# Expert rows weighted and gated as they leave PSUM, and gathers that add into the residual stream

## Chip, cores and metric

The kernel runs on one core of a Trainium2 chip, as one launch. The metric is the device time of an execution in microseconds; the time before is the median of three runs. One further execution was recorded by the profiler, and all rows below come from it. Everything is fp32; a matrix product of fp32 numbers that passes through a projection is made as three products of rounded parts (a high and a low part of each side).

## The reference

The model has two layers over 256 latent tokens and 256 context tokens of width 1024. Each layer has a part with three token mixers and a part with experts; only the second is touched. The second layer has no context output, so its expert part works on the 256 latent tokens alone.

```
h2 = modln(x, g_ffn, sh_f, sc_f)                       # per stream: latent, context
lg, le = router logits of 4 groups and 4 x 8 experts
gi = argmax(lg);  top_v, top_i = top_k(le of group gi, 2)
wts = softmax(lg)[gi] * softmax(top_v)                 # 2 weights per token
y   = (silu(h2 @ w_g[e]) * (h2 @ w_u[e])) @ w_d[e]     # for both experts e of the token
x   = x + gt_f * (wts[0] * y[e0] + wts[1] * y[e1])     # gt_f: one gate row per stream
```

There are 32 experts of inner width 256. After the second layer the latent stream passes a final RMSNorm and is the output.

## The kernel before

Tokens lie on the 128 partitions: X holds four tiles of 128 tokens (two latent, two context) by 1024, and stays on the chip through both layers. Weights pass through a ring of six 1 MB slots. SP issues their loads in one fixed order (`weight_stream`), each as soon as the instruction that last read the slot is done; at the start of layer 1 it first waits, in the SP block, until all gathers of layer 0 have landed (`got_in`). There is no planner: each engine has its own program, and semaphores tie them together.

A layer runs: input projection, attention, branch merge, output projection, norm, routing, experts, combine. The projections split each weight chunk on ScalarE into a high part (`split_w`, L1407) and on VectorE into a low part (L1743); the products are at L891.

Routing gives each token two slots. Slot numbers come from VectorE (`place`, `slots_u` at L2030): expert e owns 64 slots from 64e on, and tokens beyond 64 go to overflow blocks. The weights of a token's two experts come from `weights` (L1956 to L1960). TensorE waits for `slots_ready`, then spreads the gate rows over the partitions, and ScalarE copies them to `gate_bc` (`unspread`, L1318): one row for latent tokens, one for context tokens.

Experts go in 16 pairs; a pair fills 128 rows. Two pairs form a quad, whose 256 rows TensorE picks out of the tokens by a 0/1 table that VectorE builds (`select`, L1965 and L1971; product L1114; copy out of PSUM `take_xT`, L2053). Then per pair: gate and up products (L1122), Silu on ScalarE (L1517), product on VectorE (`take_hid`), turn (L1128), down product (L1136) into two PSUM banks, and the copy of these 128x1024 values by ScalarE (`store_y`, L1527) into one of two buffers, from which ScalarE's queue stores them to a table in HBM, `expert_rows` (L1529). The middle pairs run in a hardware loop of four pairs a turn. Overflow blocks follow in `spill`, in a branch taken only if there are any.

After the last store POOL gathers each token's two rows from the table by `slots_u` (`combine`, L794): 8 gathers of 128 rows of 4 KB in layer 0, 4 in layer 1, both rows of a tile one after the other. For each tile ScalarE multiplies the second row by its weight (`weigh`, L1583); VectorE multiplies the first and adds (L2132), multiplies by the gate row (L2136) and adds to X (L2140). In layer 0 the norm of layer 1 follows tile by tile (`square`, `scale_x`); in layer 1 the final norm and the output store.

POOL also runs, in layer 0 once `slots_ready` is there, the small loads and the strip loads for layer 1 (`small_loads` at L585, `load_rev` at L594), ahead of the gathers.

Of the kernel before, what the change touches and what calls it, by code (L numbers as in the profile page):

```python
# [274 lines left out]
def program(nc, t, out):  # L275
    ctx = ExitStack()
    with ctx:
# [14 lines left out]

# [36 lines left out]
        wts = sb("wts", [P, 2, 4])  # L330
        meta = sb("meta", [1, 1 + SPILL[0]], I32)
# [29 lines left out]
        y_sb = [tile(16, 2), tile(18, 2)]  # L361
        spill_h = sb("spill_h", [P, 2, CAP])
# [95 lines left out]
        x_moe = sem("x_moe")  # L458
# [30 lines left out]
        y_out = sem("y_out")  # L489
        y_stored = [sem(f"y_stored{b}") for b in range(2)]  # L490
# [4 lines left out]
        got_in = [sem(f"got_in{tt}") for tt in range(4)]  # L495
        gate_f_ready = sem("gate_f_ready")
        y_weighted = sem("y_weighted")
        y_summed = sem("y_summed")
        y_gated = sem("y_gated")
# [39 lines left out]
        ZEROED = 16 * (ROWS_D - MAIN) // P  # L539
# [64 lines left out]
        def _(sp):  # L604
# [100 lines left out]
        def _(pool):  # L705
# [80 lines left out]
            def combine(l):  # L786
# [16 lines left out]
            for l in range(DEPTH):  # L803
# [488 lines left out]
        def _(act):  # L1292
# [63 lines left out]
            def square(l, tt):  # L1356

                if l:
                    act.wait_ge(x_moe, tt + 1)
# [102 lines left out]
            def gates(l):  # L1462
                n = QN[l]
                fn(stat[:, 17:18], ident[:, 0:1], ACT.Sigmoid)
                for s in range(2 - l):
                    if l:
                        act.wait_ge(x_moe, QT0[1])
# [62 lines left out]

            def experts(l):
                for s in range(2 - l):
                    unspread(gate_bc[s], l, 5, s).then_inc(gate_f_ready, 1)
                silu(l, 0)
                for p in range(2):
                    silu(l, p + 1)
                    store_y(l, p)
                with act.Fori(0, LOOPED) as i:
                    for p in range(2, 2 + PPI):
                        silu(l, p + 1, i)  # L1540
                        store_y(l, p, i)
                for p in range(TAIL, NPAIR):
                    if p + 1 < NPAIR:
                        silu(l, p + 1)
# [4 lines left out]
                    store_y(l, p)  # L1549

            def spill(l):
# [5 lines left out]
                with act.If(n_spill > 0):  # L1557
# [3 lines left out]
                    with act.Fori(0, SPILL[l]) as b:  # L1561
                        with act.If(b < n_spill):
                            row = act.snap(b * CAP + MAIN)
                            act.wait_ge(step, b * 12 + 7)
                            fn(act_g[0][0:CAP, :], banks[0:CAP, G_BANK, 0:DE], ACT.Silu).then_inc(step, 1)

                            act.wait_ge(spill_out[l], b * 16 + 16)
                            act.wait_ge(step, b * 12 + 12)
                            fn(spill_y, banks[0:CAP, Y_BANK:Y_BANK + 2, :].rearrange("p a b -> p (a b)"), ACT.Copy)\
                                .then_inc(step, 1)  # L1570
# [6 lines left out]

            def weigh(l, tt):

                act.wait_ge(got_in[tt], 32 * (l + 1))  # L1580
# [623 lines left out]
```

## Time and profile before

| what | value |
|---|---|
| median of 3 runs | 1472.39 us (1469.56 to 1474.56) |
| profiled execution | 1472.76 us, span 1470.9 us |
| TensorE matmul busy | 1235.8 us, 84% of the span |
| VectorE busy | 634.0 us, 43% |
| ScalarE busy | 461.2 us, 31% |
| POOL busy | 132.7 us, 9% |
| DMA | 351.75 MB, mean 239 GB/s |
| y copy out of PSUM, ScalarE L1527 | 32 times, 1026 ns each |
| gathers, POOL L794 | 8 and 4 |

The span is the profiled stretch from the first to the last instruction; the execution's own time is 1.86 us longer. The page cuts the span into 40 slices and gives the busy share of each engine and of the core's 16 DMA engines in tenths. In a timeline row the number in brackets is the engine's idle time before the instruction, with what ended it. A stretch row gives busy times of PE, PEld, VectorE, ScalarE and POOL, then TensorE's granted clock as a share of full speed, the DMA share and GB/s.

### The profile page before, as it was taken

The numbers are of one execution on the slowest core, as the hardware profiler recorded it, in microseconds if no ns is written. First come the engines' busy times: TensorE is split into PE (matmuls) and PEld (weight loads), VectorE is DVE, ScalarE is ACT, GpSimd is POOL, SyncE is SP. The second block draws the span as 40 slices with busy tenths as digits, with TensorE's granted clock in tenths as the row PEclk, the third lists the DMA queues.
The fourth block names the chain that finished last, engine by engine and source line by source line (L and its number), as shares of the span: only waits on it lengthen the run. The fifth ranks groups of instructions, "written<-read, shape, count | busy, mean of one in ns | idle before, by whom it ended". The sixth has DMA issues, their size and how long they took to land. (4 is left out here: it accounts for less than half of the span.)

```text
span 1470.9 us, 21875 instructions
## 1 busy us (share of the span) xinstructions
PE 1235.8 (84%) x8740; PEld 933.2 (63%) x8740; DVE 634.0 (43%) x1405; ACT 461.2 (31%) x1012; POOL 132.7 (9%) x153
## 2 busy tenths in 40 slices
PE   4999898999999649899998379988999488888871
PEld 2788754788879637555565269855998465445540
DVE  1545686354445662132220185575777632111112
ACT  3433466433343321000000274255665310000002
POOL 1410000111102311000000201000011100000001
PEclk9999999999999859999999769999999799999996
DMA  9942379532322108999999684258654159999994
GB/s 357 306 127 84 110 251 317 141 95 87 115 86 87 43 5 261 377 408 422 420 410 381 261 235 147 86 206 262 190 174 166 50 217 418 422 423 423 421 423 153
DMA packets 127293, 351.75 MB, mean 239 GB/s; under 512 B 19904, under 2 KB 81536, under 8 KB 102624
## 3 DMA queue, kind: packets, MB, share of 16 engines
q1 hardware_dynamic: 115984, 315.58, 57.8%
q10 hardware_dynamic: 6576, 21.58, 3.8%
q0 software_dynamic: 4640, 13.29, 3.1%
q8 instruction: 65, 1.06, 0.3%
q14 instruction: 28, 0.23, 0.0%
HBM read 328.40 MB, written 22.02 MB: 238 GB/s over the span
## 5 line engine op out<-in xcount | busy, mean ns | idle before, releaser
L1743 DVE TENSOR_TENSOR w_lo<-ring,w_hi 128x256 fp32r<-128x256 f32 x480 | 223.0, 475 | 242.6 <-ACT w_hi L1407 241.6
L1407 ACT ACTIVATE w_hi<-ring 128x256 fp32r<-128x256 f32 x480 | 197.7, 417 | 295.7 <-PE banks L891 260.0
L1122 PE MATMUL banks<-ring,arena 128*64 128x256 f32 x2048 | 235.4, 385 | 40.4 <-issue 15.8
L891 PE MATMUL banks<-h_hi,w_hi 128*128 128x512 f32 (+1 forms) x640 | 222.4, 347 | 7.8 <-DVE h_lo L1691 5.1
L1122 PEld LDWEIGHTS banks<-ring,arena 128*64 128x64 f32 x2048 | 155.7, 138 | 111.1 <-issue 28.1
L891 PE MATMUL banks<-h_lo,w_hi 128*128 128x512 f32 (+1 forms) x640 | 220.7, 345 | 0.0
L891 PE MATMUL banks<-h_hi,w_lo 128*128 128x512 f32 (+1 forms) x640 | 220.5, 345 | 0.0
L1136 PE MATMUL banks<-ring,att 128*64 128x512 f32 x512 | 120.3, 612 | 26.3 <-issue 16.8
L891 PEld LDWEIGHTS banks<-h_hi,w_hi 128*128 128x128 f32 x640 | 123.0, 192 | 24.1 <-ACT arena L1378 4.9
L891 PEld LDWEIGHTS banks<-h_hi,w_lo 128*128 128x128 f32 x640 | 123.0, 192 | 14.2
L891 PEld LDWEIGHTS banks<-h_lo,w_hi 128*128 128x128 f32 x640 | 123.2, 193 | 13.8
L1527 ACT ACTIVATE arena<-banks 128x1024 f32<-128x1024 f32 x32 | 32.8, 1026 | 314.7 <-PE banks L1136 314.7
L2062 DVE TENSOR_TENSOR arena<-arena,banks 128x256 f32<-128x256 f32 x32 | 13.5, 421 | 226.0 <-PE banks L1122 226.0
L1114 PE MATMUL banks<-att_r,h_hi 128*128 128x256 f32 x384 | 97.3, 292 | 2.2 <-ACT gate_t L1318 2.2
L891 PE MATMUL banks<-w_hi,h_hi 128*128 128x256 f32 x320 | 92.2, 288 | 7.8 <-DVE w_lo L1743 7.5
L1136 PEld LDWEIGHTS banks<-ring,att 128*64 128x64 f32 x512 | 38.0, 139 | 90.1 <-issue 78.9
L1114 PE MATMUL banks<-att_r,h_lo 128*128 128x256 f32 x384 | 92.8, 281 | 0.0
L2053 DVE COPY arena<-banks 128x512 f32<-128x512 f32 x64 | 44.3, 692 | 109.4 <-PE banks L1114 109.4
L891 PE MATMUL banks<-w_hi,h_lo 128*128 128x256 f32 x320 | 90.5, 283 | 0.0
L891 PE MATMUL banks<-w_lo,h_hi 128*128 128x256 f32 x320 | 90.5, 283 | 0.0
L1114 PEld LDWEIGHTS banks<-att_r,h_hi 128*128 128x128 f32 x384 | 72.4, 189 | 20.2 <-issue 16.7
L1114 PEld LDWEIGHTS banks<-att_r,h_lo 128*128 128x128 f32 x384 | 72.5, 189 | 0.0
(210 smaller groups left out, 1579.8 us busy)
## 6 DMA issues: line engine op xcount, KB each, us to landing
ring<-in_w_e_gate SPq DMA_DIRECT2D x64, 1024.0 KB, 9.1
ring<-in_w_e_up SPq DMA_DIRECT2D x64, 1024.0 KB, 9.7
ring<-in_w_e_down SPq DMA_DIRECT2D x64, 1024.0 KB, 10.2
ring<-in_w_mod SPq DMA_DIRECT2D x48, 1024.0 KB, 5.8
ring<-in_w_in SPq DMA_DIRECT2D x38, 1024.0 KB, 7.2
expert_rows<-arena ACTq DMA_DIRECT2D x32, 512.0 KB, 8.2
ring<-in_w_o SPq DMA_DIRECT2D x8, 1024.0 KB, 5.2
ring<-in_w_branch SPq DMA_DIRECT2D x8, 640.0 KB, 4.7
```

What stands on the lines that cost most here:

```text
L891: ins = mm(out_ap, a, b, start=k == 0 and p_ == 0, stop=k == KD - 1 and p_ == 2)
L1114: ins = mm(out, h[:, tt, k * P:(k + 1) * P], picked[:, tt, :], start=tt == 0 and h is th_hi, stop=tt == QT[l] - 1 and h is th_lo)
L1122: ins = mm(banks[e * CAP:(e + 1) * CAP, bank, 0:DE], x[:, k, e * CAP:(e + 1) * CAP], w[:, k * DE:(k + 1) * DE], start=k == 0, stop=k == KD ...
L1136: ins = mm(banks[e * CAP:(e + 1) * CAP, Y_BANK + half, :], rows[:, k, e * CAP:(e + 1) * CAP], w[:, k * D + half * 512:k * D + half * 512 + ...
L1407: fn(w_hi[:, u % AHEAD, :, :], chunk(key)[:, q * KU:(q + 1) * KU, :], ACT.Copy).then_inc(w_hi_ready, 1)
L1527: fn(y_sb[b], banks[:, Y_BANK:Y_BANK + 2, :].rearrange("p a b -> p (a b)"), ACT.Copy).then_inc(y_out, 1)
L1743: v.tensor_tensor(w_lo[:, u % AHEAD, :, :], chunk(key)[:, q * KU:(q + 1) * KU, :], w_hi[:, u % AHEAD, :, :].bitcast(F32), ALU.subtract).th ...
L2053: v.tensor_copy(xeT[n % 2][:, 2 * q:2 * q + 2, :], banks[:, X_BANK + q % 2, :].rearrange("p (k s) -> p k s", k=2))\
L2062: v.tensor_tensor(hid[n % 2], act_g[n % 2], banks[:, U_BANK, 0:DE], ALU.mult).then_inc(hid_ready, 1)
```

## The change

A second table in HBM, `slot_weights`, has one row of two numbers per slot: the weight of the token in that slot in the column of its stream (latent or context), and zero in the other. It is zeroed once at the start. In each layer POOL scatters the weights into it by `slots_u` (8 scatters in layer 0, 4 in layer 1, each 128 rows of 8 bytes), ahead of the small loads. VectorE's `weights` lays the values out for that (`stream_w`), with a memset in layer 0 and one or two copies.

ScalarE's `experts` waits for the scatters, then loads the weights of the first two pairs; after each stored pair it loads those two pairs on (`load_w`, 1 KB). In layer 0 ScalarE scales the latent gate row by the pair's first column (`weigh_row`), VectorE adds the context gate row times the second (`both_rows`), and VectorE multiplies the down product by that row as it reads PSUM (`take_y`). In layer 1 one VectorE instruction multiplies the down product by the pair's weight and the gate row. ScalarE no longer copies; it only issues the store. VectorE waits for the gate rows before its second `select`, at the start of the stage instead of in `combine`.

The rows in `expert_rows` are thus complete terms of the residual. POOL gathers them straight into X with an addition: first the first rows of all tiles, then the second rows, each after its tile's first has landed. The weighing, adding and gating on ScalarE and VectorE are gone; the norm waits for `y_second`, and so does SP before the loads of layer 1. The overflow branch gets the same treatment (left out here).

```
+        slot_w = nc.dram_tensor("slot_weights", (ROWS_D, 2), F32, kind="Internal").ap()
...
+        stream_w = sb("stream_w", [P, 2, 4, 2])
+        pair_w = sb("pair_w", [P, 2, 2])
+        spill_w = sb("spill_w", [P, 2])
...
+        gate_row = [tile(8, 2), tile(10, 2)]
...
                     for tt in range(QT[0]):
-                        sp.wait_ge(got_in[tt], 32)
+                        sp.wait_ge(y_second[tt], 16)
                 first = AT[("eg", l, 6)]
...
+                per = ROWS_D // P
+                pool.dma_start(slot_w.rearrange("(p r) s -> p (r s)", p=P), zero[:, 0:2 * per]).then_inc(yd_zero, 16)
+            def slot_weights(l):
+                pool.wait_ge(slots_ready, l + 1)
+                pool.wait_ge(wts_ready, l + 1)
+                if l == 0:
+                    pool.wait_ge(yd_zero, ZEROED)
+                for c in range(2):
+                    for tt in range(QT[l]):
+                        pool.indirect_dma_start(
+                            out=slot_w, out_offset=bass.IndirectOffsetOnAxis(ap=slots_u[:, c, tt:tt + 1], axis=0),
+                            in_=stream_w[:, c, tt, :], in_offset=None).then_inc(slot_w_in[l], 16)
...
-                for tt in range(QT[l]):
-                    for c in range(2):
+                for c, landing in enumerate((y_first, y_second)):
+                    for tt in range(QT[l]):
+                        if c:
+                            pool.wait_ge(y_first[tt], 16 * (l + 1))
                         pool.indirect_dma_start(
-                            out=got[tt][c], out_offset=None, in_=yd,
-                            in_offset=bass.IndirectOffsetOnAxis(ap=slots_u[:, c, tt:tt + 1], axis=0))\
-                            .then_inc(got_in[tt], 16)
+                            out=X[:, tt, :], out_offset=None, in_=yd,
+                            in_offset=bass.IndirectOffsetOnAxis(ap=slots_u[:, c, tt:tt + 1], axis=0),
+                            compute_op=ALU.add).then_inc(landing[tt], 16)
...
+                slot_weights(l)
                 if l == 0:
-                    pool.wait_ge(slots_ready, 1)
                     small_loads(pool, 1)
                     load_rev(pool, 1)
...
                 if l:
-                    act.wait_ge(x_moe, tt + 1)
+                    act.wait_ge(y_second[tt], 16)
...
+            def weigh_row(l, p, i=None):
+                n = E0[l] + p
+                if l:
+                    return
+                act.wait_ge(pair_w_in[n % 2], lin(i, stores(n + 2, n % 2), 16 * PPI // 2))
+                if n >= 2:
+                    act.wait_ge(y_out, lin(i, n - 1, PPI))
+                fn(gate_row[n % 2], gate_bc[0], ACT.Copy, scale=pair_w[:, n % 2, 0:1]).then_inc(gate_row_act, 1)
+            def load_w(l, p, i=None):
+                n = E0[l] + p
+                row = p * P if i is None else act.snap(i * (PPI * P) + p * P)
+                act.dma_start(pair_w[:, n % 2, :], slot_w[bass.ds(row, P), :]).then_inc(pair_w_in[n % 2], 16)
             def store_y(l, p, i=None):
                 n = E0[l] + p
                 row = p * P if i is None else act.snap(i * (PPI * P) + p * P)
                 b = n % 2
-                if n >= 2:
-                    act.wait_ge(y_stored[b], lin(i, stores(n, b), 16 * PPI // 2))
-                act.wait_ge(down_done, lin(i, n + 1, PPI))
-                fn(y_sb[b], banks[:, Y_BANK:Y_BANK + 2, :].rearrange("p a b -> p (a b)"), ACT.Copy).then_inc(y_out, 1)
                 act.wait_ge(y_out, lin(i, n + 1, PPI))
                 act.dma_start(yd[bass.ds(row, P), :], y_sb[b]).then_inc(y_stored[b], 16)
+            def step(l, p, i=None):
+                if p + 1 < NPAIR:
+                    silu(l, p + 1, i)
+                    weigh_row(l, p + 1, i)
+                store_y(l, p, i)
+                if p + 2 < NPAIR:
+                    load_w(l, p + 2, i)
             def experts(l):
                 for s in range(2 - l):
                     unspread(gate_bc[s], l, 5, s).then_inc(gate_f_ready, 1)
+                act.wait_ge(slot_w_in[l], 32 * QT[l])
+                load_w(l, 0)
+                load_w(l, 1)
                 silu(l, 0)
+                weigh_row(l, 0)
                 for p in range(2):
-                    silu(l, p + 1)
-                    store_y(l, p)
+                    step(l, p)
                 with act.Fori(0, LOOPED) as i:
                     for p in range(2, 2 + PPI):
-                        silu(l, p + 1, i)
-                        store_y(l, p, i)
+                        step(l, p, i)
                 for p in range(TAIL, NPAIR):
-                    if p + 1 < NPAIR:
-                        silu(l, p + 1)
                     if l and p == NPAIR - 1:
                         act.wait_ge(scale_ready, SHIFTS[4])
                         load_g(4)
-                    store_y(l, p)
+                    step(l, p)
...
-            def weigh(l, tt):
-                act.wait_ge(got_in[tt], 32 * (l + 1))
-                if tt == 0:
-                    act.wait_ge(wts_ready, l + 1)
-                fn(got[tt][1], got[tt][1], ACT.Copy, scale=wts[:, 1, tt:tt + 1]).then_inc(y_weighted, 1)
...
-                weigh(l, 0)
-                for tt in range(QT[l]):
-                    if tt + 1 < QT[l]:
-                        weigh(l, tt + 1)
-                    if l == 0:
+                if l == 0:
+                    for tt in range(4):
                         square(1, tt)
-                        scale_x(1, tt)
+                        if tt:
+                            scale_x(1, tt - 1)
+                    scale_x(1, 3)
...
-                v.tensor_tensor(wts[:, 1, 0:nt], wts[:, 0, 0:nt], rt[:, 16:16 + nt], ALU.mult).then_inc(wts_ready, 1)
+                if l == 0:
+                    v.memset(stream_w[:, :, :, :], 0.0).then_inc(w_zero, 1)
+                link(v.tensor_tensor(wts[:, 1, 0:nt], wts[:, 0, 0:nt], rt[:, 16:16 + nt], ALU.mult))
+                dve.wait_ge(w_zero, 1)
+                if l == 0:
+                    v.tensor_copy(stream_w[:, :, 2:4, 1], wts[:, :, 2:4])
+                v.tensor_copy(stream_w[:, :, 0:2, 0], wts[:, :, 0:2]).then_inc(wts_ready, 1)
...
+            def both_rows(l, p, i=None):
+                n = E0[l] + p
+                if l:
+                    return
+                row = gate_row[n % 2]
+                dve.wait_ge(gate_row_act, lin(i, n + 1, PPI))
+                v.scalar_tensor_tensor(row, gate_bc[1], pair_w[:, n % 2, 1:2], row, ALU.mult, ALU.add)\
+                    .then_inc(gate_row_ready, 1)
+            def take_y(l, p, i=None):
+                n = E0[l] + p
+                b = n % 2
+                if n >= 2:
+                    dve.wait_ge(y_stored[b], lin(i, stores(n, b), 16 * PPI // 2))
+                y = banks[:, Y_BANK:Y_BANK + 2, :].rearrange("p a b -> p (a b)")
+                if l == 0:
+                    dve.wait_ge(gate_row_ready, lin(i, n + 1, PPI))
+                    dve.wait_ge(down_done, lin(i, n + 1, PPI))
+                    v.tensor_tensor(y_sb[b], y, gate_row[b], ALU.mult).then_inc(y_out, 1)
+                else:
+                    dve.wait_ge(pair_w_in[b], lin(i, stores(n + 2, b), 16 * PPI // 2))
+                    dve.wait_ge(down_done, lin(i, n + 1, PPI))
+                    v.scalar_tensor_tensor(y_sb[b], y, pair_w[:, b, 0:1], gate_bc[0], ALU.mult, ALU.mult).then_inc(y_out, 1)
...
+                both_rows(l, p, i)
                 if ahead:
-                    for q in (1, 2, 3):
+                    for q in (1, 2):
                         take_xT(l, d, q, i)
+                take_y(l, p, i)
+                if ahead:
+                    take_xT(l, d, 3, i)
                     if d + 1 < NQUAD:
                         select(l, d + 1, i)
             def experts(l):
+                dve.wait_ge(gate_f_ready, 2 if l == 0 else 3)
                 select(l, 1)
...
-            def combine(l):
-                dve.wait_ge(gate_f_ready, 2 if l == 0 else 3)
-                dve.wait_ge(wts_ready, l + 1)
-                for tt in range(QT[l]):
-                    y0, y1 = got[tt]
-                    dve.wait_ge(y_weighted, QT0[l] + tt + 1)
-                    v.scalar_tensor_tensor(y0, y0, wts[:, 0, tt:tt + 1], y1, ALU.mult, ALU.add).then_inc(y_summed, 1)
-                    if l == 0 and tt:
-                        mean_square(1, tt - 1)
-                    dve.wait_ge(y_summed, QT0[l] + tt + 1)
-                    v.tensor_tensor(y0, y0, gate_bc[tt // 2], ALU.mult).then_inc(y_gated, 1)
-                    if l == 0 and tt:
-                        scale_x(1, tt - 1)
-                    dve.wait_ge(y_gated, QT0[l] + tt + 1)
-                    v.tensor_tensor(X[:, tt, :], X[:, tt, :], y0, ALU.add).then_inc(x_moe, 1)
-                if l == 0:
-                    mean_square(1, 3)
-                    scale_x(1, 3)
...
+            def norm_x(l):
+                for tt in range(4):
+                    mean_square(l, tt)
+                    if tt:
+                        scale_x(l, tt - 1)
+                scale_x(l, 3)
```

## Rows read from the trace of the kernel before

**Rows 1.** Page, part 2: DMA share in tenths, 40 slices of 36.8 us.

```profile
DMA  9942379532322108999999684258654159999994
```

**Rows 2.** Stretches: bounds, length, busy us (instructions) per engine, clock, DMA share, GB/s.

```profile
580.00:820.00 240.00, 214.19 (x1591) 140.75 (x1591) 47.42 (x110) 19.74 (x28) 0.00 (x0) 0.99 0.99 403
1196.00:1440.00 244.00, 205.10 (x1468) 122.87 (x1465) 41.90 (x91) 21.14 (x30) 0.00 (x0) 0.98 1.00 417
```

**Rows 3.** Waits of TensorE, expert stage of layer 1: total us, times, longest.

```profile
PE banks L1122 <- DMA ring<-in_w_e_up: 9.2, 6, 1.9
```

**Rows 4.** Timeline, layer 0's end: start, us, engine, line, operation, [idle before].

```profile
832.35 1.05 POOL L794 DMA_INDIRECT att<-expert_rows,slots_u  x1 [274.05 <-issue]
833.70 0.97 POOL L794 DMA_INDIRECT att<-expert_rows,slots_u  x1 [0.30 <-issue]
847.77 42.87 SPq L647 DMA_DIRECT2D ring<-in_w_in  x16
856.04 1.22 DVE L2140 TENSOR_TENSOR X<-X,arena 128x1024 f32<-128x1024 f32 x1
859.72 1.32 ACT L1407 ACTIVATE w_hi<-ring 128x256 fp32r<-128x256 f32 x4
863.63 0.55 PE L891 MATMUL banks<-h_hi,w_hi 128*128 128x256 f32 x1 [1.73 <-DVE h_lo L1691]
```

**Rows 5.** Stretches at both layer ends: gathers, first weight chunk, last gathers, output store.

```profile
834.20:846.50 12.30, 0.00 (x0) 0.00 (x0) 6.26 (x7) 3.65 (x5) 6.39 (x7) 0.50 0.93 333
849.00:852.40 3.40, 0.89 (x5) 0.52 (x4) 3.36 (x6) 1.96 (x5) 0.00 (x0) 0.50 0.98 308
1449.00:1457.00 8.00, 0.00 (x0) 0.00 (x0) 1.10 (x1) 1.15 (x1) 2.83 (x3) 0.50 0.77 261
1468.00:1469.00 1.00, 0.00 (x0) 0.00 (x0) 0.00 (x0) 0.00 (x0) 0.00 (x0) 0.50 1.02 406
```

**Rows 6.** Timeline, end of layer 1.

```profile
1442.48 1.02 ACT L1527 ACTIVATE arena<-banks 128x1024 f32<-128x1024 f32 x1 [4.00 <-PE banks L1136]
1447.97 1.02 POOL L794 DMA_INDIRECT att<-expert_rows,slots_u  x1 [293.08 <-ACTq L1576]
1457.80 1.15 ACT L1583 ACTIVATE att<-att,wts 128x1024 f32<-128x1024 f32 x1 [2.03 <-DMA att<-expert_rows,slots_u]
1462.19 1.22 DVE L2140 TENSOR_TENSOR X<-X,att 128x1024 f32<-128x1024 f32 x1
```

**Rows 7.** Timeline, router weights of layer 0 and start of layer 1's experts.

```profile
531.66 0.16 DVE L1960 TENSOR_TENSOR wts<-wts,rt 128x4 f32<-128x4 f32 x1
531.75 0.28 DVE L1995 TENSOR_TENSOR att<-att,consts 128x128 f32<-128x128 f32 x1
1183.18 1.02 ACT L1318 ACTIVATE gate_t<-banks 128x1024 f32<-128x1024 f32 x1 [14.18 <-PE banks L837]
1184.07 0.88 DVE L1971 SCALAR_TENSOR_TENSOR att_r<-consts,sel_slot,att 128x256 fp32r<-128x256 f32 x2
1185.58 0.69 DVE L2053 COPY arena<-banks 128x512 f32<-128x512 f32 x1 [0.63 <-PE banks L1114]
```

**Rows 8.** Timeline, start of layer 0's experts: POOL and ACT.

```profile
546.15 0.61 POOL L585 DMA_DIRECT2D sinks_bc<-in_sinks  x1 [38.64 <-DVE slots_u L2030]
550.36 7.93 POOL L594 DMA_DIRECT2D strip<-in_rpb  x12
566.10 0.38 ACT L1517 ACTIVATE arena<-banks 128x256 f32<-128x256 f32 x1 [11.20 <-PE banks L1122]
```

**Rows 9.** DMA queues, three windows (0:3, 5:6, 555:562): packets, MB, share of engines.

```profile
q10 hardware_dynamic: 144, 0.00, 2.3%
q10 hardware_dynamic: 143, 0.01, 9.8%
q0 software_dynamic: 448, 0.89, 77.7%
```

**Rows 10.** One line, VectorE from PSUM: ns min/median/max, first and last start.

```profile
L1715 DVE SCALAR_TENSOR_TENSOR arena<-banks,arena x3: 1216/1225/1225, 492.8 to 1146.7; 128x1024 f32<-128x1024 f32 x3
```

More of the change, by code:

```diff
@@ L489, in program @@
         y_out = sem("y_out")
+        w_zero = sem("w_zero")
+        slot_w_in = [sem(f"slot_w_in{l}") for l in range(DEPTH)]
+        pair_w_in = [sem(f"pair_w_in{b}") for b in range(2)]
+        gate_row_act = sem("gate_row_act")
+        gate_row_ready = sem("gate_row_ready")
+        spill_w_in = [sem(f"spill_w_in{l}") for l in range(DEPTH)]
+        spill_gate = sem("spill_gate")
         y_stored = [sem(f"y_stored{b}") for b in range(2)]
@@ L494, in program @@
         rows_done = sem("rows_done")
-        got_in = [sem(f"got_in{tt}") for tt in range(4)]
+        y_first = [sem(f"y_first{tt}") for tt in range(4)]
+        y_second = [sem(f"y_second{tt}") for tt in range(4)]
         gate_f_ready = sem("gate_f_ready")
-        y_weighted = sem("y_weighted")
-        y_summed = sem("y_summed")
-        y_gated = sem("y_gated")
         fin_ready = sem("fin_ready")
@@ L538, in program @@
         Q0 = [0, NQUAD]
-        ZEROED = 16 * (ROWS_D - MAIN) // P
+        ZEROED = 16 * ((ROWS_D - MAIN) // P + 1)
         def unit_read(u):
@@ L1563, in spill @@
                             row = act.snap(b * CAP + MAIN)
+                            act.dma_start(spill_w[0:CAP, :], slot_w[bass.ds(row, CAP), :]).then_inc(spill_w_in[l], 16)
                             act.wait_ge(step, b * 12 + 7)
                             fn(act_g[0][0:CAP, :], banks[0:CAP, G_BANK, 0:DE], ACT.Silu).then_inc(step, 1)
[L1567 to L1570, printed above, removed]
                             act.wait_ge(step, b * 12 + 13)
@@ L1600, in _ @@
                 root_table()
-                weigh(l, 0)
-                for tt in range(QT[l]):
-                    if tt + 1 < QT[l]:
-                        weigh(l, tt + 1)
-                    if l == 0:
+                if l == 0:
+                    for tt in range(4):
                         square(1, tt)
-                        scale_x(1, tt)
+                        if tt:
+                            scale_x(1, tt - 1)
+                    scale_x(1, 3)
             for tt in range(2):
-                act.wait_ge(x_moe, QT0[1] + tt + 1)
+                act.wait_ge(y_second[tt], 32)
                 fn(htok[:, tt, :], X[:, tt, :], ACT.Square, accum_out=stat[:, tt:tt + 1]).then_inc(sq_done, 1)
@@ L2122, in spill @@
                                 .then_inc(step, 1)
[L2124 to L2143 removed]
+                            dve.wait_ge(spill_w_in[l], b * 16 + 16)
@@ new lines, in spill @@
+                            w = spill_w[0:CAP, :]
+                            y = banks[0:CAP, Y_BANK:Y_BANK + 2, :].rearrange("p a b -> p (a b)")
+                            if l == 0:
+                                row = gate_row[1][0:CAP, :]
+                                v.tensor_scalar(row, gate_bc[0][0:CAP, :], w[:, 0:1], None, ALU.mult)\
+                                    .then_inc(spill_gate, 1)
+                                dve.wait_ge(spill_gate, b * 2 + 1)
+                                v.scalar_tensor_tensor(row, gate_bc[1][0:CAP, :], w[:, 1:2], row, ALU.mult, ALU.add)\
+                                    .then_inc(spill_gate, 1)
+                                dve.wait_ge(spill_gate, b * 2 + 2)
@@ new lines, in spill @@
+                            dve.wait_ge(spill_out[l], b * 16 + 16)
+                            dve.wait_ge(step, b * 12 + 12)
+                            if l == 0:
+                                v.tensor_tensor(spill_y, y, row, ALU.mult).then_inc(step, 1)
+                            else:
+                                v.scalar_tensor_tensor(spill_y, y, w[:, 0:1], gate_bc[0][0:CAP, :], ALU.mult, ALU.mult)\
+                                    .then_inc(step, 1)
+            def norm_x(l):
[4 more added lines that the diff above has]
+                scale_x(l, 3)
@@ L2173, in _ @@
                     columns(1, 0)
-                combine(l)
+                    norm_x(1)
             rstd(4, [0, 1])
```

3 lines of the change are left out of this document (removed).

## The prediction

> **What bounds the kernel now.** I read the page by slices first, then stretches, waits and timelines. By slices DMA is at 9 tenths or more in two long runs, the expert stages of the two layers, and lower in most other slices [rows 1]. Cut to these stages, DMA engines are busy 0.99 and 1.00 of the time at 403 and 417 GB/s, while VectorE works 47 of 240 us and ScalarE 20 [rows 2]. TensorE's longest waits there are for weight loads [rows 3]. So inside the stages the transfers decide: work on VectorE, ScalarE or POOL is free there, and a further transfer is not. At each layer's end everything idles while the expert rows are gathered. In layer 0 POOL issues the first gather at 832.35, SP's next weight load leaves at 847.77 (it waits for the last gather), the last residual tile is done at 857.26 and layer 1's first matmul runs at 863.63 [rows 4]. In layer 1 the gathers start at 1447.97 and the last tile is done at 1463.41; only norm and store follow [rows 6]. What the change does there lies on the path; the work between carries a shift on, since TensorE sets its pace until the next stage.
>
> **Terms.** Sums are made against the profiled execution, 1472.76 us (span 1470.9 and 1.86 around it), 0.37 us above the median of the three runs.
>
> *The y step* moves from ScalarE to VectorE: 32 copies of 1.02 us go [rows 6], 32 products reading 128x1024 from PSUM come, 1.22 us by the nearest row [rows 10]. In layer 0, 16 gate rows of 1.15 us on ScalarE, the price of a scaled copy [rows 6], and 16 of about 1.22 us on VectorE come too. Per pair of 15 to 16 us this adds 2.4 us to a VectorE that idles 80%. The products wait for the down product; behind them stand one x copy, whose TensorE step comes 2 us later, and the table for the next quad, needed a pair later. So 0 inside the stage. If that cover failed it would cost 1.2 us in each of 32 pairs. After the last pair it is on the path: 0.20 longer and one hop between engines, 0.25 per layer (taken into the two ends below).
>
> *Routing.* VectorE goes without idling from the weights to the slots that TensorE waits for. Unlinked small operations start 0.09 us apart [rows 7]; a link costs about another 0.1. Layer 0 gets a memset, a link and two copies, 0.4; layer 1 a link and one copy, 0.2. Together +0.6 (0.3 to 1.0).
>
> *VectorE's new wait for the gate rows* stands ahead of the second table. In layer 1 the gate copy ends at 1184.20 and the table, now ending at 1184.95, takes 1.8 us from its first step; it would end at 1186.0, and the x copy behind it, at 1185.58 now [rows 7], moves by 0.45. In layer 0 the next x step, into the other bank, covers a delay of the same kind; 1 us if not. +0.45 (0 to 1.5).
>
> *The scatters* of slot weights are 8 and 4 instructions on POOL. Nearest row: a gather, 1.05 us and a gap of 0.30 [rows 4], so 1.3 each. Layer 0: from 546.15 the last is issued at 555.5 and seen 3 us later (the 1.85 and 1.2 of the gathers below), 558.5. ScalarE waits for that with the pair loads and the first Silu queued behind; that Silu runs at 566.10 [rows 8], so the wait and the two load issues behind it are covered by some 6 us, and in layer 1, with half as many, by about as much. 0; were a scatter twice as long, some 4 us in layer 0.
>
> *What POOL does behind them in layer 0:* 6 small loads and 12 strip loads, which now run from 546.15 to 558.29 [rows 8], move by 10 us. They keep DMA busy for 0.78 of 7 us while moving 0.89 MB [rows 9], and they run now while the ring is full, before the first Silu's gate product frees a slot. Moved, the last 3 to 4 us of them meet the weight stream, which is saturated from then on [rows 2]. Between 0 (slack elsewhere in the stage takes it up) and 4; I take the middle, +2.0, as the share of 0.99 leaves under 3 us of slack.
>
> *The pair loads:* 32 transfers of 128 rows of 8 bytes, on ScalarE's queue. Bounds from three loads of short rows: 144 packets took 2.3% of 16 engines in 3 us, which is 0.07 us of all engines; 143 took 9.8% in 1 us, 0.10; the strip loads, in 256-byte rows, give 5.4 us for 3,480 rows, 0.20 for 128 [rows 9]. 28 of them fall in saturated time: 1.9 to 5.6. I take 0.09 each, near the two loads with the most similar rows: +2.5. Zero would need slots' slack that rows 2 do not show.
> The Trainium skill (DMA: Bandwidth & Descriptors, Rules for kernel authors) says that many transfers under 64 KB pay mostly overhead and should be merged; by its table's 0.68 us for 4 KB, an estimate, 28 would cost 19 us, which the 0.07 and 0.10 of this trace contradict, so I leave it out of the sum.
>
> *The gathers.* Before: plain copies, 8 in 12.3 us in layer 0, 1.54 each, at a DMA share of 0.93 [rows 5]. The change makes each read its destination too, add and write. The trace has no such transfer. Low end: 1.54, if the second read rides in the shadow of the first. High end: one gather, one read and one further write of 512 KB one after another; the output store moves at 406 GB/s [rows 5], 1.29 each, so 4.1. I take 2.8, a gather and one more read: an engine busy 0.93 of the time has no room for the same bytes again, while the write was in the 1.54 already.
> Layer 0: first issue 832.35 + 0.25; first data 1.85 us after [rows 4, 5]; 8 x 2.8 to 856.85; 1.27 from last data to SP's load (846.5 to 847.77), 858.1. The second wave's waits for the first fall into that transfer time. The load's chunk needs 5.8: 1.05 MB are through at 852.4 [rows 5], 4.6 after issue, and 1.2 to be seen. Then ScalarE's split to the first matmul, 859.72 to 863.63, 3.9: layer 1 starts at 867.8, +4.2. What this loses sight of is the gain: the last tile's chain of weighing, adding and gating (857.26 before) is gone, but the weight load, hidden before, is late instead; by the tile alone TensorE would start at 858.1 + 6.4 = 864.5. At 1.54 the sum is 857.7 (-5.9), at 4.1 it is 878.2 (+14.6).
> Layer 1: two waves of two, all four within 8 us now [rows 5]. Issue 1448.2, data 1.35 later, lands at 1452.35 and 1455.15 plus 1.2; third issued at 1453.55, its data starts as the second ends, fourth ends at 1460.75, seen at 1461.95, against 1463.41: -1.5. At 1.54, -5.5; at 4.1, +3.7.
> The Trainium skill (Collectives: The Full Stack, The bandwidth ceiling: the fold count and why AG ≠ RS ≠ AR) says of adds done in the DMA datapath that they cost a second source read, and so about half the rate (measured 1.93): this speaks against the change. By it a gather would be 3.0 instead of 2.8 and the sum some 2 us higher, an estimate; no row here shows it.
>
> **Sum.** 0.6 + 0.45 + 2.0 + 2.5 + 4.2 - 1.5 = +8.25: 1481.0 profiled, 1480.6 as a median.
>
> **Rivals.**
> *Adding gathers land at plain speed* (faster). At 333 GB/s the gathers stay below the 406 and 417 that other transfers reach [rows 2, 5], so the engines may wait for scattered rows and read the destination meanwhile; against it, the share of 0.93. -5.9 - 5.5 + 5.55 = -5.85: 1466.5. It decides below 1.65 us per gather; the sum crosses zero near 2.1.
> *Adds one step after another*, 4.1 us: 14.6 + 3.7 + 5.55 = +23.9, 1496. For it: each row must be read twice and then written; against it: queues keep many rows in flight. From 3.4 up it takes the sum past 1488.
> *The stage absorbs the short transfers*, gathers at 2.8: 0.6 + 0.45 + 4.2 - 1.5 = +3.75, 1476.1, no change that can be told. Any gather of 1.65 to 2.45 with the stage costs comes out here too.
> *Part of the change does nothing:* no overflow block ran, as POOL's gathers follow the last store directly [rows 6]; those edits cost and bring 0 in every case.
>
> **Chances.** Forecast 0.40 (own range 1477 to 1487), plain speed 0.23, one after another 0.18, absorbed 0.19. A measurement of this kernel tells 0.3%, 4.4 us, from no change. Faster 0.23, same 0.19, slower 0.58. The range runs from the plain case, 1466, to a gather of about 3.6, 1491; beyond lie about 0.1 on the upper side and 0.1 below.
>
> **What would show it.** Time from the first gather's issue to SP's first load in layer 0: 25.5 us by the forecast, 15.4 now, 15 if plain. SP's load, not the last tile, ahead of the first matmul. Last landing in layer 1 about 14 us after the first issue. Expert stages 2 to 4 us longer each in layer 0 and 1 to 2 in layer 1, at the same DMA share; VectorE's y products never on the chain of waits. The first Silu of layer 0 at 566 to 567; a later one means the scatters are dearer. The forecast is wrong if a gather stays under 1.65 us, or if the pair loads cost over 0.2 us each.

## The result

The changed kernel takes 1489.32 us (median of 4 runs, 1486.10 to 1491.20); the kernel before, run beside it, 1473.47 us (4 runs). The ratio is 1.0118, interval 1.0091 to 1.0144: slower, by 15.9 us between the medians and 17.4 by the ratio. The forecast was 1480.6 us, range 1466 to 1491. The profiled execution is 1490.51 us, its span 1488.7 against 1470.9 us.

### The profile page after: what moved, and what is told of

Its sections match the earlier page's. It is cut to its first block and busy times, and to the rows that moved or that the text cites. A ratio compares the mean times of both kernels' runs of the same rounds, so it can differ in the third digit from the quotient of the medians.

```text
span 1488.7 us, 21993 instructions
## 1 busy us (share of the span) xinstructions
PE 1245.1 (84%) x8740; PEld 937.8 (63%) x8740; DVE 669.0 (45%) x1439; ACT 439.3 (30%) x990; POOL 153.1 (10%) x166
## 3 DMA queue, kind: packets, MB, share of 16 engines
q8 instruction: 65, 1.06, 0.3%
## 5 line engine op out<-in xcount | busy, mean ns | idle before, releaser
L1148 PE MATMUL banks<-ring,arena 128*64 128x256 f32 x2048 | 239.4, 390 | 41.5 <-issue 15.9
L1162 PE MATMUL banks<-ring,att 128*64 128x512 f32 x512 | 125.3, 634 | 27.4 <-issue 15.6
L1541 ACT ACTIVATE arena<-banks 128x256 f32<-128x256 f32 x32 | 12.3, 383 | 398.9 <-PE banks L1148 398.8
L2100 DVE TENSOR_TENSOR arena<-arena,banks 128x256 f32<-128x256 f32 x32 | 13.5, 421 | 227.3 <-PE banks L1148 227.3
L820 POOL DMA_INDIRECT X<-expert_rows,slots_u x12 | 18.8, 1570 | 548.7 <-ACTq L1616 540.3
```

What stands on the lines that cost most here:

```text
L820: pool.indirect_dma_start(out=X[:, tt, :], out_offset=None, in_=yd, in_offset=bass.IndirectOffsetOnAxis(ap=slots_u[:, c, tt:tt + 1], axis= ...
L1148: ins = mm(banks[e * CAP:(e + 1) * CAP, bank, 0:DE], x[:, k, e * CAP:(e + 1) * CAP], w[:, k * DE:(k + 1) * DE], start=k == 0, stop=k == KD ...
L1162: ins = mm(banks[e * CAP:(e + 1) * CAP, Y_BANK + half, :], rows[:, k, e * CAP:(e + 1) * CAP], w[:, k * D + half * 512:k * D + half * 512 + ...
L1541: fn(act_g[n % 2], banks[:, G_BANK, 0:DE], ACT.Silu).then_inc(silu_ready, 1)
L2100: v.tensor_tensor(hid[n % 2], act_g[n % 2], banks[:, U_BANK, 0:DE], ALU.mult).then_inc(hid_ready, 1)
```

## The profile after

The slices, two DMA queues and the gathers on the page of the changed kernel answer [rows 1]; q10 is ScalarE's queue, which now carries the pair loads too:

```profile
DMA  9942379323223009999999694267554059999995
q10 hardware_dynamic: 11184, 21.62, 3.9%
L820 POOL DMA_INDIRECT X<-expert_rows,slots_u x12 | 18.8, 1570 | 548.7 <-ACTq L1616 540.3
```

One gather occupies POOL for 1.57 us, where [rows 4] has 0.97 to 1.05. Stretches of the changed kernel (columns as in [rows 2, 5]) show layer 0's experts, layer 0's gathers, layer 1's experts and layer 1's gathers:

```profile
580.00:820.00 240.00, 218.45 (x1598) 144.27 (x1600) 80.42 (x137) 20.33 (x27) 0.00 (x0) 0.97 1.00 403
840.60:862.40 21.80, 1.51 (x7) 1.54 (x8) 1.08 (x6) 4.35 (x9) 10.94 (x8) 0.50 1.01 191
1208.00:1454.00 246.00, 208.06 (x1470) 122.98 (x1465) 57.91 (x104) 5.75 (x15) 0.00 (x0) 0.97 1.00 413
1469.00:1477.00 8.00, 0.00 (x0) 0.00 (x0) 0.00 (x0) 0.00 (x0) 3.08 (x2) 0.50 0.97 172
```

The stages are as full as before; VectorE has taken over the y step from ScalarE and still idles two thirds of the time. The gathers are what differs: the DMA engines are busy all the time (a share of 1.01) and deliver 191 GB/s, where the plain ones delivered 333 at 0.93 [rows 5]. Eight in 21.8 us are 2.73 us each, against 1.54.

The timeline of layer 0's end in the changed kernel, beside [rows 4]:

```profile
838.96 1.72 POOL L820 DMA_INDIRECT X<-expert_rows,slots_u  x1 [270.72 <-ACTq L1616]
840.99 1.58 POOL L820 DMA_INDIRECT X<-expert_rows,slots_u  x1 [0.30 <-issue]
863.52 1.06 ACT L1388 ACTIVATE arena<-X 128x1024 f32<-128x1024 f32 x1 [0.29 <-DMA X<-expert_rows,slots_u]
863.66 12.45 SPq L657 DMA_DIRECT2D ring<-in_w_in  x6
869.88 1.33 ACT L1433 ACTIVATE w_hi<-ring 128x256 fp32r<-128x256 f32 x4 [3.13 <-DMA ring<-in_w_in]
873.81 0.55 PE L917 MATMUL banks<-h_hi,w_hi 128*128 128x256 f32 x1 [4.63 <-DVE h_lo L1723]
```

The last tile's square starts when its row lands, with no step on VectorE between, but SP's weight load leaves only then, 24.7 us after the first gather (15.4 before), and ScalarE's split idles 3.13 us for the weights. The weight load, hidden before, ends last.

The timeline of layer 1's end in the changed kernel, beside [rows 6]:

```profile
1458.98 1.28 DVE L2134 SCALAR_TENSOR_TENSOR arena<-banks,pair_w,gate_t 128x1024 f32<-128x1024 f32 x1 [3.94 <-PE banks L1162]
1465.38 1.61 POOL L820 DMA_INDIRECT X<-expert_rows,slots_u  x1 [269.62 <-ACTq L1616]
1471.77 1.54 POOL L820 DMA_INDIRECT X<-expert_rows,slots_u  x1 [2.91 <-DMA X<-expert_rows,slots_u]
1474.64 1.54 POOL L820 DMA_INDIRECT X<-expert_rows,slots_u  x1 [1.33 <-DMA X<-expert_rows,slots_u]
1481.14 1.06 ACT L1644 ACTIVATE arena<-X 128x1024 f32<-128x1024 f32 x1 [2.19 <-DMA X<-expert_rows,slots_u]
```

With two tiles only, POOL stands for 2.91 us until the first of the first rows is seen to have landed (6.4 us after its issue), and the last row is seen 6.5 us after its own issue at 1474.64.

Cut at the same events, the two profiled spans differ so (us; an interval is one profile each):

| from ... to | before | changed | difference | forecast |
|---|---|---|---|---|
| start ... layer 0's slots | 545.69 | 545.25 | -0.44 | +0.4 |
| slots ... first Silu, layer 0 | 20.41 | 20.48 | +0.07 | 0 |
| first Silu ... first gather, layer 0 | 266.25 | 273.23 | +6.98 | +3.5 |
| first gather ... layer 1's first product | 31.28 | 34.85 | +3.57 | +3.95 |
| first product ... layer 1's slots | 315.51 | 316.35 | +0.84 | +0.2 |
| slots ... first Silu, layer 1 | 15.26 | 17.10 | +1.84 | +0.45 |
| first Silu ... first gather, layer 1 | 253.57 | 258.12 | +4.55 | +1.5 |
| first gather ... last tile's mean square | 16.66 | 16.94 | +0.28 | -1.75 |
| ... end | 6.27 | 6.38 | +0.11 | 0 |

The excess over the forecast lies in the two expert stages, at the start of layer 1's, and in layer 1's gathers; layer 0's gathers cost what was forecast.

The start of layer 0's experts tells of the first. In the changed kernel TensorE stops for want of weights: the two up loads that SP issues at the first Silu (565.73) land after 10.6 and 14.2 us, where the same loads of the kernel before land after 4.8 and 6.9, and TensorE's wait ends at 580.42, just behind the second landing. So SP's second pair of up loads leaves at 586.56, 20.8 us after the first Silu (13.6 in the kernel before, where it left at 579.67). The products ahead of the wait and behind it, SP's load, and five stretches of 4 us from just ahead of the first Silu on:

```profile
572.13 3.67 PE L1148 MATMUL banks<-ring,arena 128*64 128x256 f32 x32
580.42 6.11 PE L1148 MATMUL banks<-ring,arena 128*64 128x256 f32 x32 [4.62 <-issue]
586.56 0.81 SPq L672 DMA_DIRECT2D ring<-in_w_e_up  x2
561.73:565.73 4.00, 3.71 (x35) 2.99 (x37) 0.15 (x1) 0.00 (x0) 4.00 (x7) 1.00 1.00 112
565.73:569.73 4.00, 3.42 (x32) 2.40 (x28) 0.42 (x1) 1.42 (x2) 2.51 (x4) 1.00 0.99 144
569.73:573.73 4.00, 3.90 (x34) 3.30 (x36) 1.11 (x2) 0.00 (x0) 0.00 (x0) 1.00 0.98 301
573.73:577.73 4.00, 2.08 (x20) 1.11 (x16) 0.00 (x0) 1.42 (x2) 0.00 (x0) 1.00 1.02 276
577.73:581.73 4.00, 1.31 (x7) 0.85 (x8) 0.00 (x0) 0.00 (x0) 0.00 (x0) 0.61 1.00 384
```

The DMA engines are full all the time, but move 112 and 144 GB/s while the strip loads run and 301 and 276 while they finish. TensorE then works 1.31 of 4 us and its granted clock falls to 0.61, on the way to the lower of its two levels (1.2 and 2.4 GHz). The 32 products behind the wait take 6.11 us, the 32 ahead of it took 3.67.

## The experiments

The first four ran on one chip (before: 1470.94 us median of 20 runs), the others on another (1470.20, 24 runs); each ratio is against before on the same chip.

**1. The strip loads early.** In POOL's program of the changed kernel:

```diff
-                slot_weights(l)
                 if l == 0:
-                    small_loads(pool, 1)
                     load_rev(pool, 1)
+                slot_weights(l)
+                if l == 0:
+                    small_loads(pool, 1)
```

> The changed kernel, but POOL issues the 12 strip loads for layer 1 before the scatters of slot weights in layer 0, so that they run while the router still decides and DMA idles; the six small loads stay behind the scatters. In the changed kernel layer 0's expert stage, from the first Silu to the first gather, took 273.2 us against 266.3 before, and TensorE waited 4.6 us for an up weight right at its start. Theory A (the strip loads, pushed 10 us later, share DMA with the first weight loads and that delay runs through the stage): the stage falls to 267 to 269 us, the 4.6 us wait goes, and the whole time falls by 4 to 6 us to about 1484. Theory B (the delay comes from the 8-byte pair loads or from the y products on VectorE, and the start merely shows it first): the stage stays above 271 us and the time within 2 us of the changed kernel.

Measured: 1478.77 us, ratio 1.0069 (1.0043 to 1.0096), 0.49% or 7.2 us under the changed kernel's ratio (some 2 to 13 by the two intervals). The same stretches behind the first Silu in this kernel, and SP's second pair of up loads, 13.6 us after that Silu again:

```profile
581.53 0.96 SPq L672 DMA_DIRECT2D ring<-in_w_e_up  x2
567.97:571.97 4.00, 3.41 (x32) 2.40 (x28) 0.42 (x1) 1.42 (x2) 0.00 (x0) 1.00 0.78 252
571.97:575.97 4.00, 3.91 (x34) 3.31 (x36) 1.11 (x2) 0.00 (x0) 0.00 (x0) 1.00 1.02 426
575.97:579.97 4.00, 4.00 (x40) 2.69 (x38) 0.00 (x0) 1.42 (x2) 0.00 (x0) 1.00 0.98 393
```

The wait of 4.62 us is gone and the 7.3 us of SP's lateness with it. Layer 0's stage (first Silu to first gather) takes 263.86 us, 9.4 less than in the changed kernel. Theory A held, with more to gain than it said.

**2. Plain gathers.** The changed kernel with

```diff
-                            axis=0),
-                            compute_op=ALU.add).then_inc(landing[tt], 16)
+                            axis=0)).then_inc(landing[tt], 16)
```

> The changed kernel with its gathers as plain copies into the same tiles of X, same order and same waits; left out is the addition, so X holds the second expert rows alone. Theory A (the add itself costs DMA time, 2.73 us per gather against 1.54): from the first gather's issue to SP's next load 15 to 16 us instead of 24.7, the first matmul of layer 1 about 9 us earlier, the second tile of layer 1's end seen 11 to 12 us after the first issue instead of 15.8, and the whole time 11 to 14 us lower, near 1476 to 1478. Theory B (the order in two waves with waits between them is what costs, or POOL's longer issue of 1.55 us): these stretches fall by less than 4 us in all.

Measured: 1471.02 us, ratio 1.0010 (0.9988 to 1.0032), 1.1% or 15.9 us under the changed kernel's. Its gathers of layer 0 as a stretch, then the timeline of both layers' ends:

```profile
838.20:850.80 12.60, 0.00 (x0) 0.00 (x0) 0.90 (x4) 2.88 (x6) 6.16 (x7) 0.50 0.92 328
836.43 1.03 POOL L820 DMA_INDIRECT X<-expert_rows,slots_u  x1 [268.39 <-ACTq L1615]
852.03 12.62 SPq L657 DMA_DIRECT2D ring<-in_w_in  x6
861.42 0.36 PE L916 MATMUL banks<-h_hi,w_hi 128*128 128x256 f32 x1 [3.89 <-DVE h_lo L1722]
1460.76 0.94 POOL L820 DMA_INDIRECT X<-expert_rows,slots_u  x1 [2.53 <-DMA X<-expert_rows,slots_u]
```

The price falls back to 12.6 / 8 = 1.58 us, and POOL's own time with it (0.93 to 1.03). First gather to layer 1's first product is 24.99 us: the add inside the gathers costs 34.85 - 24.99 = 9.9 us in layer 0, and the removed chain on ScalarE and VectorE was worth 31.28 - 24.99 = 6.3. In layer 1, gather to mean square is 13.30: the add costs 3.6, the chain was worth 3.4. There POOL still waits 2.53 us between the two waves. The add's price in both layers, 9.9 and 3.6, makes 13.5 of the 15.9 us; the rest is within the error of the timed ratios.

**3. Two pair loads instead of 32.** In the changed kernel `load_w(l, p + 2, i)` is left out and the two waits on the weights are for the first load of each buffer.

> The changed kernel with only the first two pair loads of each layer; the other 28 loads of 1 KB are left out, so later pairs use the weights of the first two. Theory A (each of them takes 0.09 us of all DMA engines from a saturated stage): layer 1's stage, first Silu to first gather, falls from 258.1 by 1 to 2 us, layer 0's from 273.2 by 1 to 2, the whole time by 2 to 4 us. Theory B (they are dearer, 0.2 us and more, and explain most of the 11.5 us by which the two stages grew): the stages fall by 3 us or more each and the time by 6 or more. Theory C (they are free, hidden by the requests in flight): below 1 us in all.

Measured: 1487.55 us, ratio 1.0114 (1.0088 to 1.0140). Against the changed kernel's 1.0118 nothing is seen; 2.5 us would not stand out. Layer 1's stage is shorter, 254.90 against 258.12 us. Layer 0's takes 270.91, against 273.23 in the changed kernel and 270.94 in experiment 2, both of which have the loads.

**4. The y step on VectorE alone.** In the kernel before, ScalarE's copy of y goes to VectorE, ahead of the last x copy:

```diff
-                fn(y_sb[b], banks[:, Y_BANK:Y_BANK + 2, :].rearrange("p a b -> p (a b)"), ACT.Copy).then_inc(y_out, 1)
+                v.tensor_copy(y_sb[b], y).then_inc(y_out, 1)
```

> The kernel before with one part of the change alone: the y values are copied out of PSUM by VectorE instead of ScalarE, unweighted, at the place in VectorE's order where the change has its product (ahead of the quad's last x copy). Theory A (the y step is nearly free in the stage; it costs on the path at the last two pairs, where the turned hidden copy waits behind it, and a little where the x copy waits): each stage grows by 0.5 to 2 us, the whole time by 1 to 4 us. Theory B (VectorE's order is what lengthened the stages): 3 to 5 us per stage, 6 to 10 in all. Theory C: no change within 1 us.

Measured: 1472.47 us, ratio 1.0011 (0.9987 to 1.0035). The move costs nothing that can be told.

**5. Two adds on VectorE.** Experiment 1, with the adds taken out of the gathers:

```diff
-                            out=X[:, tt, :], out_offset=None, in_=yd,
+                            out=got[tt][c], out_offset=None, in_=yd,
...
+                    dve.wait_ge(y_first[tt], 16 * (l + 1))
+                    v.tensor_tensor(x, x, got[tt][0], ALU.add).then_inc(y_added, 1)
...
+                    dve.wait_ge(y_second[tt], 16 * (l + 1))
+                    dve.wait_ge(y_added, QT0[l] + tt + 1)
+                    v.tensor_tensor(x, x, got[tt][1], ALU.add).then_inc(x_moe, 1)
```

The gathers go tile by tile, without a wait between them.

> The changed kernel with the strip loads ahead of the scatters, and with plain gathers of both rows into tiles of their own, in the order of the tiles; VectorE adds the two rows to X, 1.2 us each. Theory: weighing as PSUM is read is worth its place, and only the add inside the gathers (9.9 us in layer 0, 3.6 in layer 1 by the traces of the changed kernel and of the one with plain gathers) and the late strip loads (7 us) lose. Then layer 1's first product comes 25 to 26 us after layer 0's first gather (31.3 before) because the weight load, not the tile, ends last; layer 1's end is 1 to 2 us shorter than before (one add behind the last gather instead of three steps), and some 4 us stay for the routing, the y step and the pair loads: 3 to 5 us faster than before, 0.997 of its time. Rival: the two adds put the last tile back behind the weights, 30 us again, and the time is before's or some 3 us over it.

Measured: 1464.55 us, ratio 0.9963 (0.9943 to 0.9982): faster than both kernels, 5.4 us under before (some 3 to 8 by the interval). Its timeline at layer 0's end, from the first gather (828.02) on:

```profile
843.25 22.34 SPq L659 DMA_DIRECT2D ring<-in_w_in  x10
844.34 1.23 DVE L2221 TENSOR_TENSOR X<-X,arena 128x1024 f32<-128x1024 f32 x1
849.74 1.34 ACT L1435 ACTIVATE w_hi<-ring 128x256 fp32r<-128x256 f32 x4 [0.93 <-DMA ring<-in_w_in]
853.67 0.55 PE L919 MATMUL banks<-h_hi,w_hi 128*128 128x256 f32 x1 [2.77 <-DVE h_lo L1723]
```

The last add ends 2.3 us after SP's load leaves, and the split waits 0.93 us for weights: tile and weights now end nearly together, 25.65 us after the first gather. In layer 1, gather to mean square is 12.64 us, 4.0 less than before.

**6. The same without 28 pair loads.** Experiment 5 with the edit of experiment 3.

> The kernel with two adds, and 28 of its 32 pair loads left out: pairs from the third on are weighed with the weights of the first two, so the output's values are not the reference's. At the prediction's 0.09 us for each load it is 2.5 us faster than the kernel with two adds; at the upper bound of 0.20 it is 5.6 us faster; if the stage absorbs short transfers, the same within 1.5 us.

Measured: 1463.33 us, ratio 0.9948 (0.9926 to 0.9970): 0.15% or 2.2 us under experiment 5, with an interval of some 4 us to either side. Layer 1's stage says more: 256.1 to 258.4 us in the five profiles with pair loads (the changed kernel, experiments 1, 2, 5 and 8), 254.90 and 255.02 in the two without. The means differ by 2.5 us for 14 loads. In layer 0 such differences run from 0 (experiments 2 and 3) to 2.4 (experiments 5 and 6).

**7. The strip loads early in the kernel before.** `load_rev(pool, 1)` goes ahead of POOL's wait for the slots.

> The kernel before, with the strip loads issued ahead of the wait for the slots instead of behind it. Theory: in the kernel before they ran in idle DMA time ahead of the first Silu, so an earlier place brings nothing: the same within 1.5 us, and the 7 us that the early place brought in the changed kernel are the whole price of the late one. Rival: the last of them met the expert weights in the kernel before too, and 2 to 4 us come back.

Measured: 1469.06 us, ratio 0.9997 (0.9979 to 1.0015): the same. The early place is worth nothing that can be told (2.5 us would hardly be), so experiment 1 prices the late one.

**8. The strip loads in mid-stage.** In the changed kernel:

```diff
                     small_loads(pool, 1)
+                    pool.wait_ge(y_stored[0], 16 * 4)
                     load_rev(pool, 1)
```

> The changed kernel, with the strip loads issued in the middle of layer 0's experts (POOL waits for the store of the seventh pair) instead of at their start. Theory A: what counts is the DMA time that they take from the weights, wherever in the saturated stage, 5 to 8 us: as the changed kernel, 1.012 of before's time, with SP's third-next load at the stage's start on time again and the delay at the seventh pair. Theory B: it is the start that is tender, where the ring has just begun to run and a late load idles TensorE; in the middle the ring's slack absorbs them: 6 to 8 us faster than the changed kernel, 1.007.

Measured: 1490.52 us, ratio 1.0137 (1.0112 to 1.0163), as slow as the changed kernel. SP's second pair of up loads is on time, 13.6 us after the first Silu. POOL issues the loads at 701.53 and TensorE's longest wait of the stage follows:

```profile
701.53 7.95 POOL L604 DMA_DIRECT2D strip<-in_rpb  x12 [140.37 <-DMA expert_rows<-arena]
717.28 6.39 PE L1149 MATMUL banks<-ring,arena 128*64 128x256 f32 x32 [6.53 <-DMA ring<-in_w_e_up]
```

Theory A holds: the loads cost as much in the middle of the full stage as at its start. It is not the start that is tender.

## Why the prediction was right, and where it was not

*What bounds the kernel.* The reading stood: work on VectorE was free in the stages (experiment 4), transfers in them and the gathers at their ends were not.

*Gathers of layer 0.* Forecast 2.8 us each and a weight load that ends last; measured 2.73, SP's load after 24.7 us (forecast 25.5) and +3.57 for +3.95. Both parts held by themselves: the chain taken away was worth 6.3 (5.9 + 0.25 forecast for the plain case), the add cost 9.9 (10.1). So neither rival price, 1.54 or 4.1, was met. What the row shows, 333 to 191 GB/s, is a factor of 1.74. The Trainium skill (Collectives: The Full Stack, The bandwidth ceiling: the fold count and why AG ≠ RS ≠ AR) says of another transfer that adds, a ReduceScatter, that the add needs two source reads and that it ran at 1/1.93 of the rate of a copy. This trace agrees with the direction, at a factor somewhat below; that a second read is what costs here no run shows.

*Gathers of layer 1: wrong by 2.0 us*, -1.75 forecast, +0.28 measured. The add was well sized (4.0 forecast between the two prices, 3.6 measured). The step that failed is the saving at plain speed: -5.75 was forecast (-5.5 and the 0.25 of the last pair), and 3.4 is what the plain gathers brought. The forecast had the two waves too short, each from issue to sight. At plain speed its first landing is seen 4.09 us after the first issue, and the last 5.63 us after the third issue; experiment 2 shows 4.77 and 7.35. With the add it had 5.35 and 8.40; the changed kernel shows 6.39 and 9.37, 2.0 us more in all. With two tiles the second wave does not follow closely: POOL idles 2.91 us, and around the second wave's issues the DMA engines have gaps, here a share of 0.62:

```profile
1473.00:1474.00 1.00, 0.00 (x0) 0.00 (x0) 0.00 (x0) 0.00 (x0) 0.31 (x1) 0.50 0.62 119
```

Experiment 5, which has no waves, brought 4.0 us even with two adds.

*The strip loads: the largest miss.* The mechanism was forecast, its size was not: +2.0 with bounds of 0 and 4; experiment 1 measures 7.2 (2 to 13). The duration was taken too short: 5.4 us, from a window that cuts the loads [rows 9]. In experiment 1 they run alone, and of a window of 20 us (500 to 520; columns as in [rows 9]) POOL's queue, q0, takes 42.5%, 8.5 us:

```profile
q0 software_dynamic: 569, 1.18, 42.5%
```

In the changed kernel q0 takes 56.2% of the 16 us from 561 on, 9.0 us, and 4.7 of the 16 lie ahead of the first Silu. So 4.3 us or more meet the weights, where I had 3 to 4. q1, which carries the weights, moves 1.93 MB there, and 3.98 MB in the same 16 us of experiment 1 (563 to 579):

```profile
q0 software_dynamic: 598, 1.16, 56.2%
q1 hardware_dynamic: 255, 1.93, 40.3%
```

The step that failed is the slack: I halved the cost because a share of 0.99 might leave 3 us, and the stage took up none of it that shows, neither at the start nor in the middle (experiment 8). The Trainium skill (DMA: Bandwidth & Descriptors, Specifications) wants 512 bytes or more of a transfer for line rate; these rows have 256 by the kernel's code, and the stretch at a share of 1.00 and 112 GB/s agrees.

*The pair loads.* 0.09 us each were forecast, +2.5 in all. Layer 1's stage says 2.5 for its 14, 0.18 each, near the upper bound of 0.20; layer 0's says 0 to 2.4 for its 14; the timed pair says 2.2 us for all 28 and can't tell 0 from 6. The size stays open.

*The y step, routing and scatters.* Experiment 4 and the table bear out the first inside the stage. That the y products would never stand on the chain of waits was wrong: at the end of a layer they do. The turn of layer 1's last pair and the down product behind it, in the kernel before and in the changed one:

```profile
1437.29 0.51 PE L1128 MATMUL banks<-consts,arena 128*128 128x128 f32 x2
1438.73 3.65 PE L1136 MATMUL banks<-ring,att 128*64 128x512 f32 x16 [0.93 <-DMA ring<-in_w_e_down]
1453.22 0.50 PE L1154 MATMUL banks<-consts,arena 128*128 128x128 f32 x2
1455.19 3.65 PE L1162 MATMUL banks<-ring,att 128*64 128x512 f32 x16 [1.46 <-DVE att L2107]
```

The down product now waits for a VectorE copy that stands behind the y product of the pair before, and after it comes the last y product. From that turn to the first gather it takes 10.68 and 10.70 us in the kernel before and experiment 7, 11.33 in experiment 4, 11.83 and 11.84 in experiments 3 and 6, and 12.12 to 12.16 in the changed kernel and experiments 1, 2, 5 and 8. So the last pair costs 1.5 us more in layer 1, where 0.25 was forecast: 0.6 of it comes with the y step on VectorE alone, and 0.3 goes with the pair loads; the rest no run separates. In layer 0 the same stretch grew by 0.17 (11.30 to 11.47). Routing to the slots grew by 0.26 and 0.19 us, 0.45 for 0.6. The scatters were covered: +0.07 at the first Silu.

*Not forecast: the clock at the start of layer 1's experts.* TensorE's x steps ran at the lower level, a granted clock of 0.53 from 1196 to 1200, until 9.5 us after the slots. One of these products in the changed kernel, and one in experiment 1, where the clock rose some 4 us after the slots:

```profile
1196.30 0.41 PE L1140 MATMUL banks<-att_r,h_hi 128*128 128x256 f32 x1
```

```profile
1186.82 0.28 PE L1141 MATMUL banks<-att_r,h_hi 128*128 128x256 f32 x1
```

Slots to first Silu take 17.1 to 17.2 us in the changed kernel and in experiments 3, 5, 6 and 8, 15.4 and 15.7 in 2 and 1, whose work in that stretch is the same, and 14.8 to 15.3 in the old form. So some 1.5 of the 1.84 us are the clock's and go with something that differs between profiles; what decides it stays open.

*Sum.* By the table the profiled execution exceeds its forecast of 1481.0 by 9.5 us: 3.5 in layer 0's stage, 3.05 in layer 1's (1.2 of them in the last pair), 2.0 in layer 1's gathers, 1.4 at the start of layer 1's experts, and small terms that nearly cancel (-0.4). A caution goes with layer 0's stage: the 266.25 of the kernel before is the longest of its kind, so the table's +6.98 understates what the late strip loads add. Profiles of that stage with the strip loads early or in their old place run from 260.3 to 266.3 us, with the loads late from 270.9 to 275.9. The two groups are apart, but 2 us between two profiles mean little. The time lies outside the forecast's own 1477 to 1487 and inside the stated 1466 to 1491 only because that range was drawn up to a gather of about 3.6 us. No gather took that long, so that the range holds is luck: the excess came from the strip loads, the last pair, the waves of layer 1 and the clock. By the time alone the rival of adds one after another, which passes 1488, would look right too; its 4.1 us per gather were not met.

## What to carry to other kernels

An add folded into a transfer is paid in transfer time: where the end of a stage waits for these transfers, leave the gathers plain and let an idle engine add. What helped here was weighing as PSUM is read, and it helps without the add. And count a moved step's own DMAs, whole: a dozen loads of short rows, free in an idle gap, cost some 7 us at the start of a saturated stage and 10 in its middle, each give or take 5 or 6.

## What the hardware showed that was not expected

- An adding gather holds POOL for 1.54 to 1.72 us, a plain one mostly for 0.93 to 1.06.
- Twelve loads of 96 KB in 256-byte rows take 8.5 us of all 16 engines alone, 139 GB/s, and slow the weights beside them to less than half (1.93 against 3.98 MB in 16 us).
- Two stretches of the same TensorE work, behind the same wait, ran at a granted clock that rose some 4 us after the slots in one kernel (experiment 1) and 9.5 us after them in the other (the changed kernel).
